# Quarter-weight sums by accumulating DMAs, the norm factor on the value branch, and small fp32 products as split float32r passes, in a two-layer hybrid trunk

## The chip, the cores and the metric

The kernel runs on one core of a Trainium2 chip. The metric is device microseconds of one execution, from the first instruction to the last; smaller is better. TensorE (PE) multiplies, VectorE (DVE), ScalarE (ACT) and GpSimd (POOL) work on SBUF and PSUM, and SyncE (SP) issues the loads.

## The reference

Two layers on one sequence of 512 tokens with 1024 features, in float32. Layer 0 mixes tokens by sliding-window attention with 16 query heads and 4 key heads, layer 1 by gated linear attention (GLA) with 4 heads. After each mixer stands a gated feed-forward network (FFN) of hidden width 2816. Every sub-layer reads an RMS norm, and so does the output.

```python
def rmsnorm(x, g):
    xf = xf * lax.rsqrt(jnp.mean(xf * xf, axis=-1, keepdims=True) + EPS)

def gla(h, w_in, w_gate, b_gate, norm_w, w_o):
    gk = jax.nn.log_sigmoid((ga @ w_gate + b_gate).astype(jnp.float32)) / B_GATE_NORM
    bcum = jnp.cumsum(gk.reshape(shp_k), axis=2)
    ...

def conv_ffn(h, w_up, conv_w, conv_b, w_down):
    u = h @ w_up
    gate, up = u[..., :D_FF], u[..., D_FF:]
    ...  # conv: causal, depthwise, width 3, on gate
    return (jax.nn.silu(conv) * up) @ w_down

for i in range(DEPTH):
    h = rmsnorm(x, mix_norm[i])
    y = swa_sink_attention(...) if i % 2 == 0 else gla(...)
    x = x + y
    x = x + conv_ffn(rmsnorm(x, ffn_norm[i]), ...)
return rmsnorm(x, final_norm)
```

## The kernel before

**Layout and products.** Activations lie with features on the 128 partitions and the 512 tokens in the free dimension (X is 8 tiles of 128x512). Each big product is computed in float32r, from operands that are split into a high part (a cast on ACT) and a low part (a subtraction on DVE), in three passes: high·high, low·high, high·low. The work on a weight is therefore: SP loads it raw (WRAW), ACT casts (WH, line 863), DVE subtracts (WL, line 1260), PE multiplies (line 444). A *unit* is 128 output columns, 24 matmuls of 128x512; there are four slots of WRAW, WH and WL that the units pass in turn. Each unit's four products come one after the other on PE, whose order is written out by hand, as is that of DVE, ACT, POOL and SP. Every engine works through its own list in order and waits on semaphores.

**FFN.** Each layer's FFN runs in two chunks of the hidden width (c0 with 6 pairs of 128-wide hidden tiles, c1 with 5), named L0c0, L0c1, L1c0 and L1c1 below. In the *up phase* of a chunk each hidden tile takes two units, one for the gate branch and one for the value branch. The norm's factor R (one number per token, spread over the partitions) is multiplied in afterwards: DVE takes the gate unit out of PSUM as GS<-PS,R (line 1294), ACT and DVE convolve (903, 1301, 1303), ACT applies SiLU, POOL multiplies the result with R (CV<-CV,R, line 1834, at each chunk's last tile line 1460 on DVE), and DVE multiplies with the value unit in PSUM (line 1311). DVE then adds pairs for a Strassen-like scheme (RW, lines 1319 to 1326), and ACT and DVE split those (AH, AL).

**Down phase.** The down projection multiplies in 7 products instead of 8 per round, 4 rounds per chunk (n counts rounds, r is the one within the chunk). A round's weights are the quarters W11, W12, W21, W22 and the sums Z1 = W21+W22, Z3 = W21+W11, Z2 = Z1+W11 and Z4 = Z2+W12. Each product is 18 (c0) or 15 (c1) matmuls of 128x256 (line 497). The products come in the order Z1, W11, W12, Z2, Z4, Z3, then W22 after Z1 of the next round; the last round has W11, W22, Z1, Z2, Z4, Z3, W12, W22. After a product DVE adds the bank to X (line 1393: `take`), each raw quarter or sum goes through ACT (937) and DVE (1348) for its high and low parts. For r = 0 the sums Z1 and Z3 come from a load of W21 and an accumulating DMA issued by POOL (line 1839, in all 8). For r = 1 to 3 DVE adds them: sum_z1 (line 1356) and sum_z3 (line 1363), from two raw buffers that SP fills, W21 after sum_z3 of the round before has read them, W22 after the low part of Z3 (line 329 and 333). DVE's list holds sum_z1 of the next round ahead of later takes.

**Norms.** Four RMS norms (st = 0 to 3) add squares over feature tiles on POOL (SS, line 1824) and sum over partitions on PE with a full fp32 product by a matrix of ones (mean_square, line 461). ACT takes the root (STD, 897), DVE the reciprocal (R, 1288). The product stands after the first unit that follows the norm. At layer boundaries DVE splits X into XH and XL (x_lo, line 1277).

**GLA start.** A small product GA gives 16 gate ranks; DVE scales them by R into GAT. Four gate logits (line 696), one per 128 tokens, are fp32 products of 48 rows, two after each of the units 1 and 2 of the GLA (unit j is `B_V + j`). ACT and DVE make GK of them (line 1668), and cumulate (line 705) after units 4 and 6 sums GK along the tokens.

Of the kernel before, what the change touches and what calls it, by code (L numbers as in the profile page):

```python
# [45 lines left out]
RANK = 16  # L46
# [44 lines left out]
def trunk(nc, xT, gains, w_qkv, sinks, rel_bias, w_o, w_bin, w_ga, w_gate, b_norm, w_bo, w_up, conv_w, conv_b,  # L91
          w_down0, w_down1, onehot, ident, causal, causal_pair, out, bias_rows):
    with ExitStack() as ctx:
# [37 lines left out]
        GA = place("GA", [P, KT_D, P], F32R)  # L131
        place_at[0] += 512 - 64
# [9 lines left out]
        ONES = place("ONES", [P, P])  # L142
        CONSTS = 11
# [97 lines left out]
        sq_ready, ss_ready = sem("sq_ready"), sem("ss_ready")  # L241
        ms_done, std_ready, r_ready = sem("ms_done"), sem("std_ready"), sem("r_ready")
# [9 lines left out]
        silu_ready, slr_ready, ah_ready, al_ready = sem("silu_ready"), sem("slr_ready"), sem("ah_ready"), sem("al_ready")  # L252
# [12 lines left out]
        plain = {name: sem(f"plain_{name}") for name in ("Z1", "Z3", "W11", "W12", "W22")}  # L265
        raw21_landed, raw22_landed = sem("raw21_landed"), sem("raw22_landed")
        added = {name: sem(f"added_{name}") for name in ("Z1", "Z3")}
        summed = {name: sem(f"summed_{name}") for name in ("Z1", "Z2", "Z3", "Z4")}
# [33 lines left out]
        def _(sp):  # L302
# [24 lines left out]
            def load_21(n):  # L327

                sp.dma_start(RAW21[:, 0:down_cols(n)], quarter(n, "W21")).then_inc(raw21_landed, 16)

            def load_22(n):

                sp.dma_start(RAW22[:, 0:down_cols(n)], quarter(n, "W22")).then_inc(raw22_landed, 16)

            def load_up(layer, chunk):
# [1674 lines left out]
```

## Time and profile before

| | us |
|---|---|
| median of 3 runs | 1113.72 (1111.28 to 1113.85) |
| the profiled execution, its own time | 1112.34 |
| its span | 1110.5 |
| TensorE busy | 1078.2 |
| VectorE busy | 765.6 |
| ScalarE busy | 490.3 |
| GpSimd busy | 158.5 |

The span reaches from the first to the last instruction in the trace; the execution's own time lies 1.8 us above it. TensorE's granted clock was 0.995 of full speed over the span. A busy time is the sum of an engine's instructions; TensorE is busy 97% of the span, so that what can be won without taking work from it is the remaining idle time, and a place where its clock was lower.

### The profile page before, as it was taken

How to read it: one execution, taken by the hardware profiler on the slowest of the kernel's cores; microseconds unless marked ns; L12 is line 12 of the kernel's file. 1: busy time of each engine (PE TensorE's matmuls, PEld its weight loads, DVE VectorE, ACT ScalarE, POOL GpSimd, SP SyncE). 2: the span in 40 equal slices, each digit the busy share in tenths (PEclk: the TensorE clock that was granted, in tenths of full speed). 3: DMA queues.
4: the chain of work that ended last, by engine and by line, in shares of the span. 5: the costliest groups of instructions: out<-in, count | busy, mean ns of one | idle time of the engine just before them, and what ended most of it. 6: DMA issues, size and time to landing. Idle time of an engine off the chain costs nothing.

```text
span 1110.5 us, 15662 instructions
## 1 busy us (share of the span) xinstructions
PE 1078.2 (97%) x5896; PEld 919.9 (83%) x5896; DVE 765.6 (69%) x1061; ACT 490.3 (44%) x755; POOL 158.5 (14%) x126
## 2 busy tenths in 40 slices
PE   6999999999999999989999999999999999999986
PEld 5888778888999888879788888878888999888886
DVE  4588666676986565998343656866676986565986
ACT  6366554443433334445652245444443433434442
POOL 6100030112000112012020221030112000112012
PEclk9999999999999999999999999999999999999998
DMA  6512032225242224241222211132225242224232
GB/s 193 157 59 74 22 112 95 94 94 169 88 146 100 95 95 154 73 141 64 76 77 95 81 52 58 59 112 95 94 94 171 86 155 92 95 94 155 72 117 88
DMA packets 39704, 112.38 MB, mean 101 GB/s; under 512 B 4769, under 2 KB 9537, under 8 KB 39650
## 3 DMA queue, kind: packets, MB, share of 16 engines
q1 hardware_dynamic: 34592, 106.45, 28.2%
q0 software_dynamic: 1152, 2.88, 1.6%
q10 hardware_dynamic: 3906, 2.31, 1.1%
q8 instruction: 36, 0.59, 0.2%
q14 instruction: 18, 0.15, 0.0%
HBM read 108.21 MB, written 2.88 MB: 100 GB/s over the span
## 4 chain that ended last, share of the span: by engine, by line
PE 43%; DVE 6%; ACT 2%; issue 1%; DMA 1%; POOL 0%; DVEq 0%; ACTq 0%; POOLq 0%
PE PS L444 33%; PE PS L497 6%; DVE WL L1260 1%; DVE DL_Z L1348 1%; PE PS L744 1%; ACT WH L863 1%; DVE DL_W L1348 1%; DVE X L1789 0%; PE PS L776 0%; PE PS L763 0%; DVE X L1393 0%; ACT SQ L893 0%; PE PS L747 0%; DVE DRAW_Z L1385 0%; DMA RAW<-w_down 0%
## 5 line engine op out<-in xcount | busy, mean ns | idle before, releaser
L444 PE MATMUL PS<-XH,WH 128*128 128x512 f32 x992 | 394.3, 397 | 8.7 <-DVE XL L1277 8.6
L444 PE MATMUL PS<-XH,WL 128*128 128x512 f32 x992 | 387.4, 391 | 0.0
L444 PE MATMUL PS<-XL,WH 128*128 128x512 f32 x992 | 387.1, 390 | 0.0
L444 PEld LDWEIGHTS PS<-XH,WH 128*128 128x128 f32 x992 | 186.9, 188 | 52.5 <-issue 11.4
L1260 DVE TENSOR_TENSOR WL<-WRAW,WH 128x1024 fp32r<-128x1024 f32 x137 | 193.4, 1412 | 51.5 <-ACT WH L863 50.8
L444 PEld LDWEIGHTS PS<-XL,WH 128*128 128x128 f32 x992 | 187.1, 189 | 39.2 <-issue 1.7
L444 PEld LDWEIGHTS PS<-XH,WL 128*128 128x128 f32 x992 | 186.8, 188 | 39.3
L863 ACT CAST WH<-WRAW 128x1024 fp32r<-128x1024 f32 x137 | 142.4, 1043 | 156.3 <-DMA WRAW<-w_up 99.5
L1834 POOL TENSOR_TENSOR CV<-CV,R 128x512 f32<-128x512 f32 x40 | 62.1, 1553 | 498.7 <-ACT CV L909 498.7
L497 PE MATMUL PS<-AH,DH_Z 128*128 128x256 f32 x352 | 99.5, 283 | 7.9 <-DVE X L1393 7.3
L1294 DVE TENSOR_TENSOR GS<-PS,R 128x512 f32<-128x512 f32 x44 | 30.4, 692 | 110.7 <-PE PS L444 110.5
L497 PE MATMUL PS<-AH,DL_Z 128*128 128x256 f32 x352 | 98.2, 279 | 0.0
L497 PE MATMUL PS<-AL,DH_Z 128*128 128x256 f32 x352 | 98.2, 279 | 0.0
L497 PE MATMUL PS<-AH,DH_W 128*128 128x256 f32 x264 | 73.7, 279 | 3.3 <-DVE X L1393 3.3
L497 PEld LDWEIGHTS PS<-AH,DH_Z 128*128 128x128 f32 x352 | 66.9, 190 | 10.0 <-DVE X L1393 8.5
L903 ACT ACTIVATE CV<-GS,CONVB,CONVW 128x512 f32<-128x512 f32 x44 | 36.0, 819 | 88.7 <-DVE GS L1294 88.7
L497 PE MATMUL PS<-AL,DH_W 128*128 128x256 f32 x264 | 73.2, 277 | 0.0
L497 PE MATMUL PS<-AH,DL_W 128*128 128x256 f32 x264 | 73.1, 277 | 0.0
L937 ACT CAST DH_Z<-DRAW_Z 128x768 fp32r<-128x768 f32 (+1 forms) x48 | 37.5, 782 | 76.7 <-DVE DRAW_Z L1356 49.0
L497 PEld LDWEIGHTS PS<-AL,DH_Z 128*128 128x128 f32 x352 | 66.9, 190 | 0.2
L497 PEld LDWEIGHTS PS<-AH,DL_Z 128*128 128x128 f32 x352 | 66.9, 190 | 0.0
L1824 POOL TENSOR_TENSOR SS<-SS,SQ 128x512 f32<-128x512 f32 x33 | 45.9, 1392 | 104.2 <-ACT SQ L893 101.5
(219 smaller groups left out, 1515.1 us busy)
## 6 DMA issues: line engine op xcount, KB each, us to landing
WRAW<-w_up SPq DMA_DIRECT2D x88, 512.0 KB, 3.2
WRAW<-w_bin SPq DMA_DIRECT2D x24, 512.0 KB, 3.2
DRAW_W<-w_down SPq DMA_DIRECT2D x24, 384.0 KB, 3.7
DRAW_W<-w_down SPq DMA_DIRECT2D x24, 320.0 KB, 3.4
WRAW<-w_qkv SPq DMA_DIRECT2D x11, 512.0 KB, 4.5
RAW<-w_down SPq DMA_DIRECT2D x12, 384.0 KB, 3.0
RAW<-w_down SPq DMA_DIRECT2D x12, 320.0 KB, 2.9
WRAW<-w_o SPq DMA_DIRECT2D x7, 512.0 KB, 3.2
```

Of the source, the lines that this page charges most:

```text
L444: last = mm(PS[:, bank], w[:, c:c + P], x[:, kb], start=start and n == 0 and w is wh and x is hi, stop=stop and n == len(kbs) - 1 and w is wl)
L497: last = mm(PS[:, bank, 0:TH], w[:, c], act_part[:, kb, x], start=start and kb == 0 and w is DH[name] and act_part is AH, stop=kb == PAIRS ...
L744: mm(PS[:, B4, c], EN[:, h, c], EP[:, h, c], start=True, stop=True)
L863: nc.scalar.copy(WH[s][:], WRAW[s][:]).then_inc(hi_ready, 1)
L903: A(CV[:, par], GS[:, par, 2:T + 2], ACT.Identity, bias=CONVB[:, layer, tile], scale=CONVW[:, layer, tile, 2]).then_inc(c0_ready, 1)
L937: nc.scalar.copy(DH[name][:, c], raw[:, c]).then_inc(down_hi[name], 1)
L1260: tt(WL[s][:], WRAW[s][:], WH[s][:].bitcast(F32), ALU.subtract).then_inc(lo_ready, 1)
L1294: tt(GS[:, par, 2:T + 2], PS[:, 2 * par], R[:], ALU.mult).then_inc(unit_evac, 2)
L1348: tt(DL[name][:, c], raw[:, c], DH[name][:, c].bitcast(F32), ALU.subtract).then_inc(down_lo[name], 1)
L1824: nc.gpsimd.tensor_tensor(SS[:], SS[:], SQ[:, par], ALU.add).then_inc(ss_ready, 1)
L1834: nc.gpsimd.tensor_tensor(CV[:, j], CV[:, j], R[:], ALU.mult).then_inc(slr_ready, 1)
```

## The change

- **Sums by DMA.** For every round, Z1 and Z3 are now a load of W21 (line 329 before) into a buffer and an accumulating DMA of W22 or W11 onto it, issued by POOL: 32 such DMAs instead of 8. DVE's 12 sum_z1 and 12 sum_z3 go. There are four buffers WSUM (over RW and GS, which are free in the down phase) for r = 1 to 3; SP queues the loads in another order: W21 for Z1 of the next round after the last convolution of the chunk, for Z3 of it and both sums of round 2 after the last low part of the activations, and for round 3 after the low parts of round 1's sums.
- **R on the value branch.** DVE takes the value unit out of PSUM as RW<-PS,R (`values`, new), which releases the bank, and multiplies with the SiLU in SBUF. POOL's CV<-CV,R and DVE's line 1460 go.
- **Lists of DVE and ACT.** The order at the end of the up phase, in the rounds, and around the norms is written anew. The six x_lo of a layer's end stood two to a round from round 1 on and now all stand in the last round.
- **Norm sums.** For st = 1, 2, 3 the sum over partitions is two float32r passes, of a high part SSH (ACT) and a low part SSL (DVE), and stands one unit later.
- **Gate logits.** Each is one float32r product of 128 rows in four blocks (WGR and GAT, split on POOL and DVE) instead of an fp32 product of 48 rows. The logits and what ACT and DVE make of them stand one unit later (after units 2 and 3); cumulate stays after units 4 and 6. Three more constants are loaded at the start.

```diff
+        def with_sum(n, name):
+            if n % 4 == 0:
+                return DRAW["Z1"] if name == "Z1" else Z3RAW
+            return WSUM[((3, 1) if name == "Z1" else (0, 2))[n % 2 == 0]]
...
+            def load_21(n, name):
+                sp.dma_start(with_sum(n, name)[:, 0:down_cols(n)], quarter(n, "W21"))\
+                    .then_inc(first_half[name, n % 2], 16)
 ...  # load_up
                 for j in range(last - SLOTS, last):
                     load(u0 + j, w_up[layer, j])
+                sp.wait_ge(conv_ready, FT * layer + F0[chunk] + 2 * PAIRS[chunk])
+                load_21(n + 1, "Z1")
                 sp.wait_ge(unit_done, u0 + last)
                 load_down(n, "W22")
-                sp.wait_ge(t_ready, FT * layer + F0[chunk] + 2 * PAIRS[chunk])
-                load_21(n + 1)
-                sp.wait_ge(al_ready, AL_LAYER * layer + AL_COUNT[chunk] + 2 * PAIRS[chunk] + 1)
-                load_22(n + 1)
 ...  # load_round
-                if r in (1, 2):
-                    sp.wait_ge(down_lo["Z3"], n + 1)
-                    load_22(n + 1)
+                if r == 1:
+                    sp.wait_ge(down_lo["Z1"], n + 1)
+                    load_21(n + 2, "Z1")
...
-                if r < 2:
-                    sp.wait_ge(summed["Z3"], later(n + 1))
-                    load_21(n + 2)
+                if r == 0:
+                    layer, chunk = n // 8, n // 4 % 2
+                    sp.wait_ge(al_ready, AL_LAYER * layer + AL_COUNT[chunk] + 2 * PAIRS[chunk] + 1)
+                    load_21(n + 1, "Z3")
+                    load_21(n + 2, "Z1")
+                    load_21(n + 2, "Z3")
+                if r == 1:
+                    sp.wait_ge(down_lo["Z3"], n + 1)
+                    load_21(n + 2, "Z3")
 ...  # mean_square, on PE
+                pe.wait_ge(ssl_ready, st)
+                mm(PS[:, B4], ONESR[:], SSH[:], start=True, stop=False)
+                mm(PS[:, B4], ONESR[:], SSL[:], start=False, stop=True).then_inc(ms_done, 1)
 ...  # GLA, on PE
-                mm(PS[:, B6 + t % 2], GAT[0:LO + RANK, t * P:(t + 1) * P], WG[0:LO + RANK, :],
-                   start=True, stop=True).then_inc(z_done, 1)
+                mm(PS[:, B6 + t % 2], GAT[:, t * P:(t + 1) * P], WGR[:], start=True, stop=True).then_inc(z_done, 1)
...
-                if 1 <= j <= 2:
-                    gate_logits(2 * j - 2)
-                    gate_logits(2 * j - 1)
+                if j == 0:
+                    mean_square(2)
+                if 2 <= j <= 3:
+                    gate_logits(2 * j - 4)
+                    gate_logits(2 * j - 3)
                 if j in (4, 6):
                     cumulate(j - 4)
 ...  # DVE
+            def values(layer, m, par):
+                dve.wait_ge(unit_done, UP[layer] + 2 * m + 2)
+                tt(RW[:, 3 * par:3 * par + 2], halves(PS[:, 2 * par + 1]), halves(R[:]), ALU.mult)\
+                    .then_inc(value_ready, 1)
 ...  # POOL
+                def add_quarter(n, name):
+                    onto, src = with_sum(n, name), "W22" if name == "Z1" else "W11"
+                    pool.wait_ge(first_half[name, n % 2], 16 * (n // 2 + 1))
+                    pool.dma_start(onto[:, 0:down_cols(n)], quarter(n, src), accum_op=ALU.add)\
+                        .then_inc(added[name, n % 2], 16)
```

**DVE at the border of an up phase and its down phase (layer 0, c0).** DL_Z_79 is the low part of Z2, DL_W_82 that of W12, DRAW_Z_65 the raw Z4, DL_Z_64 that of Z4, WSUM_124 the buffer with Z1 of round 1; RW<-PS,R is `values`, and X<-X,PS the takes. Before:

```order
L1311 TENSOR_TENSOR RW<-PS,CV 128x512
L1319 SCALAR_TENSOR_TENSOR RW<-RW 128x256
L1385 TENSOR_TENSOR DRAW_Z_65<-DRAW_Z_80,DRAW_W_83 128x768
L1301 SCALAR_TENSOR_TENSOR CV<-GS,CONVW,CV 128x512
L1303 SCALAR_TENSOR_TENSOR CV<-GS,CONVW,CV 128x512
L1330 TENSOR_TENSOR AL<-RW,AH 128x512
L1348 TENSOR_TENSOR DL_W_82<-DRAW_W_83,DH_W_81 128x768
L1348 TENSOR_TENSOR DL_Z_79<-DRAW_Z_80,DH_Z_78 128x768
L1460 TENSOR_TENSOR CV<-CV,R 128x512
```

Now, from the same place up to the first takes:

```order
L1331 SCALAR_TENSOR_TENSOR CV<-GS,CONVW,CV 128x512
L1333 SCALAR_TENSOR_TENSOR CV<-GS,CONVW,CV 128x512
L1368 TENSOR_TENSOR AL<-RW,AH 128x512
L1405 TENSOR_TENSOR DRAW_Z_65<-DRAW_Z_80,DRAW_W_83 128x768
L1385 TENSOR_TENSOR DL_W_82<-DRAW_W_83,DH_W_81 128x768
L1341 TENSOR_TENSOR RW<-PS,R 128x512
L1349 TENSOR_TENSOR RW<-RW,CV 128x512
...
L1413 TENSOR_TENSOR X<-X,PS 128x256
L1377 TENSOR_TENSOR AL<-RW,AH 128x768
L1385 TENSOR_TENSOR DL_Z_79<-DRAW_Z_80,DH_Z_78 128x768
```

The sum Z4 stands behind the last convolution, a take stands between the two last AL, and Z2's low part is the last of the phase instead of standing ahead of the last gated product.

**DVE in the last round of layer 0 (c1).** XL<-X,GAIN,XH is x_lo, DL_W_70 the low part of W22, WL_52 and WL_55 those of the GLA's first two units. Before:

```order
L1277 SCALAR_TENSOR_TENSOR XL<-X,GAIN,XH 128x512
L1393 TENSOR_TENSOR X<-X,PS 128x256
L1277 SCALAR_TENSOR_TENSOR XL<-X,GAIN,XH 128x512
L1393 TENSOR_TENSOR X<-X,PS 128x256
L1348 TENSOR_TENSOR DL_W_70<-DRAW_W_71,DH_W_69 128x640
L1393 TENSOR_TENSOR X<-X,PS 128x256
L1260 TENSOR_TENSOR WL_52<-WRAW_53,WH_51 128x1024
```

Now:

```order
L1301 SCALAR_TENSOR_TENSOR XL<-X,GAIN,XH 128x512
L1413 TENSOR_TENSOR X<-X,PS 128x256
L1301 SCALAR_TENSOR_TENSOR XL<-X,GAIN,XH 128x512 x2
L1413 TENSOR_TENSOR X<-X,PS 128x256
L1385 TENSOR_TENSOR DL_W_70<-DRAW_W_71,DH_W_69 128x640
L1301 SCALAR_TENSOR_TENSOR XL<-X,GAIN,XH 128x512
L1413 TENSOR_TENSOR X<-X,PS 128x256
L1284 TENSOR_TENSOR WL_52<-WRAW_53,WH_51 128x1024
L1301 SCALAR_TENSOR_TENSOR XL<-X,GAIN,XH 128x512
L1413 TENSOR_TENSOR X<-X,PS 128x256
L1301 SCALAR_TENSOR_TENSOR XL<-X,GAIN,XH 128x512
L1284 TENSOR_TENSOR WL_55<-WRAW_56,WH_54 128x1024
```

Six x_lo stand among the takes of this round instead of two.

**DVE at the start of the GLA.** R is followed by what makes GAT; GK are two gate steps, VTT a value unit taken out of PSUM. Before:

```order
L1288 RECIPROCAL R<-STD 128x512
L1663 TENSOR_TENSOR GAT<-PS,R 16x512 x2
L1688 TENSOR_TENSOR VTT<-PS,R 128x512
L1260 TENSOR_TENSOR WL_61<-WRAW_62,WH_60 128x1024
L1688 TENSOR_TENSOR VTT<-PS,R 128x512
L1260 TENSOR_TENSOR WL_52<-WRAW_53,WH_51 128x1024
L1668 SCALAR_TENSOR_TENSOR GK<-PS,GT 128x512 x2
```

Now:

```order
L1312 TENSOR_TENSOR SSL<-SS,SSH 128x512
L1318 RECIPROCAL R<-STD 128x512
L1688 TENSOR_TENSOR KS<-PS,R 128x512
L1691 CAST GAT<-KS 16x512 x4
L1694 TENSOR_TENSOR GAT<-KS,GAT 16x512
L1718 TENSOR_TENSOR VTT<-PS,R 128x512
L1284 TENSOR_TENSOR WL_61<-WRAW_62,WH_60 128x1024
...
L1284 TENSOR_TENSOR WL_55<-WRAW_56,WH_54 128x1024
L1698 SCALAR_TENSOR_TENSOR GK<-PS,GT 128x512 x2
```

The first two GK stand one value unit and one weight low part later, and the weight of unit 3 (WL_61) behind five more instructions.

## Rows read from the trace of the kernel before

**Rows 1.** The page, parts 1, 5 and 6: busy time, instruction groups, DMA landings.
```profile
PE 1078.2 (97%) x5896; PEld 919.9 (83%) x5896; DVE 765.6 (69%) x1061; ACT 490.3 (44%) x755; POOL 158.5 (14%) x126
...
L1834 POOL TENSOR_TENSOR CV<-CV,R 128x512 f32<-128x512 f32 x40 | 62.1, 1553 | 498.7 <-ACT CV L909 498.7
...
RAW<-w_down SPq DMA_DIRECT2D x12, 320.0 KB, 2.9
```

**Rows 2.** Waits of PE: engine, line, releaser; total us, times, longest.
```profile
PE PS L497 <- DVE X L1393: 10.6, 10, 2.5
PE PS L444 <- DVE XL L1277: 8.6, 3, 7.7
PE PS L461 <- POOL SS L1824: 1.6, 4, 1.0
```

**Rows 3.** The chain that ended last, in order of time: start, us.
```profile
588.60 32.69 PE PS L444 x144
...
891.58 43.17 PE PS L497 x378
```

**Rows 4.** Windows on PE: us, busy (x), PEclk, DMA share, GB/s.
```profile
292.71:351.60 58.89, 58.00 (x506) 1.00 0.41 135
460.41:517.13 56.72, 51.08 (x421) 0.97 0.38 121
498.09:501.50 3.41, 3.41 (x18) 0.50 0.71 285
875.78:934.59 58.81, 57.99 (x506) 1.00 0.41 135
1043.40:1095.01 51.61, 47.76 (x406) 1.00 0.33 103
```

**Rows 5.** Timeline of L1c1: start, us, engine, operation [idle before <- releaser].
```profile
1041.41 0.75 DVE L1303 SCALAR_TENSOR_TENSOR CV<-GS,CONVW,CV 128x512 f32<-128x512 f32 x1
...
1073.37 0.33 SPq L333 DMA_DIRECT2D RAW<-w_down  x1
...
1076.44 1.07 DVE L1356 TENSOR_TENSOR DRAW_Z<-RAW,RAW 128x640 f32<-128x640 f32 x1 [0.97 <-issue]
...
1077.89 0.39 PE L497 MATMUL PS<-AH,DH_Z 128*128 128x256 f32 x1 [1.47 <-DVE X L1393]
```

**Rows 6.** Groups of DVE by shape: busy us, mean ns, idle before.
```profile
L1393 DVE TENSOR_TENSOR X<-X,PS 128x256 f32<-128x256 f32 x112 | 46.3, 416 | 20.0 <-PE PS L497 19.6
...
L1294 DVE TENSOR_TENSOR GS<-PS,R 128x512 f32<-128x512 f32 x44 | 30.4, 692 | 110.7 <-PE PS L444 110.5
...
L1277 DVE SCALAR_TENSOR_TENSOR XL<-X,GAIN,XH 128x512 fp32r<-128x512 f32 x32 | 25.9, 824 | 14.9 <-ACT XH L892 12.7 <-ACT XH L878 2.3
...
L1348 DVE TENSOR_TENSOR DL_W<-DRAW_W,DH_W 128x640 fp32r<-128x640 f32 x24 | 19.7, 827 | 1.3 <-ACT DH_W L937 1.1
...
L1356 DVE TENSOR_TENSOR DRAW_Z<-RAW,RAW 128x640 f32<-128x640 f32 x6 | 7.2, 1205 | 3.8 <-issue 3.8
```

**Rows 7.** Line 1839, POOL's accumulating DMAs, 8 of them.
```profile
DMA to landing us min/median/max: 4.2/5.2/6.7
```

**Rows 8.** Timeline of the second norm (st = 1).
```profile
166.59 1.12 PE L461 MATMUL PS<-SS,ONES 128*128 128x512 f32 x2 [0.19 <-POOL SS L1824]
...
167.75 0.69 ACT L897 ACTIVATE STD<-PS,EPSC 128x512 f32<-128x512 f32 x1 [1.34 <-PE PS L461]
...
168.47 3.35 DVE L1288 RECIPROCAL R<-STD 128x512 f32<-128x512 f32 x1 [3.08 <-ACT STD L897]
...
172.53 1.21 DVE L1260 TENSOR_TENSOR WL<-WRAW,WH 128x1024 fp32r<-128x1024 f32 x1
```

**Rows 9.** Timeline of the gates in the GLA.
```profile
540.96 1.98 PE L696 MATMUL PS<-WG,GAT 48*128 48x512 f32 x4 [0.16 <-DVE GK L1668]
...
548.02 1.29 DVE L1668 SCALAR_TENSOR_TENSOR GK<-PS,GT 128x512 f32<-128x512 f32 x2 [2.56 <-ACT GT L1169]
...
554.79 1.95 PE L705 MATMUL PS<-CAUSAL,GK 128*128 128x128 f32 x16
```

More of the change, by code:

```diff
@@ L131, in trunk @@
         GA = place("GA", [P, KT_D, P], F32R)
+        ONESR = place("ONESR", [P, P], F32R)
+        ONES = ONESR[:].bitcast(F32)
+        SSH = place("SSH", [P, T], F32R, at=weights_at + 32 * KIB)
+        SSL = place("SSL", [P, T], F32R, at=weights_at + 34 * KIB)
+        WGR = place("WGR", [P, BH * HK], F32R, at=weights_at + 36 * KIB)
+        GA_ROWS = (0, LO, 2 * LO, 3 * LO)
         place_at[0] += 512 - 64
@@ L174, in trunk @@
         RW = place("RW", [P, 8, TH])
-        RAW21 = place("RAW21", [P, PAIRS[0] * P], at=place_at[0] - 32 * TH)
-        RAW22 = place("RAW22", [P, PAIRS[0] * P], at=place_at[0] - 20 * TH)
+        sums_at = place_at[0] - 32 * TH
         GS = place("GS", [P, 2, T + 2])
+        WSUM = [place(f"WSUM{i}", [P, PAIRS[0] * P], at=sums_at + 4 * i * PAIRS[0] * P) for i in range(4)]
+        assert sums_at + 16 * PAIRS[0] * P <= place_at[0]
         end_ffn = place_at[0]
@@ L264, in trunk @@
         t_ready, nt2_ready, gated_ready = sem("t_ready"), sem("nt2_ready"), sem("gated_ready")
[L265 to L268, printed above, removed]
+        plain = {name: sem(f"plain_{name}") for name in ("W11", "W12", "W22")}
+        first_half = {(name, r): sem(f"first_half_{name}_{r}") for name in ("Z1", "Z3") for r in range(2)}
+        added = {(name, r): sem(f"added_{name}_{r}") for name in ("Z1", "Z3") for r in range(2)}
+        summed = {name: sem(f"summed_{name}") for name in ("Z2", "Z4")}
         down_hi = {name: sem(f"down_hi_{name}") for name in PRODUCTS}
@@ L845, in spread @@
                     pe.wait_ge(diag_ready, t + 1)
-                    last = mm(PS[:, END_BANKS[half][1], j * P:(j + 1) * P], ONES[:], STD[:, t * P:(t + 1) * P],
+                    last = mm(PS[:, END_BANKS[half][1], j * P:(j + 1) * P], ONES, STD[:, t * P:(t + 1) * P],
                               start=True, stop=True)
@@ L962, in up_steps @@
                 odd_step(pairs - 2)
+                weight_hi(n, "Z1")
                 hi_unit(u0 + 4 * pairs - 1)
@@ L1030, in _ @@
             nc.scalar.copy(WARM[:, 0:1], EPSC[:])
+            nc.scalar.copy(ONESR[:], STD[:, 0:P]).then_inc(onesr_ready, 1)
             act.wait_ge(first_landed, 16)
@@ L1432, in up_steps @@
                 convolve(layer, f0, 0)
+                values(layer, f0, 0)
                 lo_unit(u0 + 4)
@@ L1526, in down_rounds @@
                     lo_unit(next_unit)
+                if st is not None:
+                    x_lo(st, 4)
                 take_z3(m)
+                if st is not None:
+                    x_lo(st, 5)
                 if next_unit is not None:
@@ L1659, in _ @@
             dve.wait_ge(small_set, 3)
-            for first in (0, LO):
+            link(tt(KS[:, 0], PS[:, B5], R[:], ALU.mult))
+            for first in GA_ROWS:
                 rows = slice(first, first + RANK)
-                last = tt(GAT[rows, :], PS[rows, B5], R[rows], ALU.mult)
-            last.then_inc(ga_ready, 1)
+                nc.vector.tensor_copy(GAT[rows, :], KS[rows, 0]).then_inc(gah_ready, 1)
+            dve.wait_ge(gah_ready, 4)
+            rows = slice(2 * LO, 2 * LO + RANK)
+            tt(GAT[rows, :], KS[rows, 0], GAT[rows, :].bitcast(F32), ALU.subtract).then_inc(ga_ready, 1)
             def log_gates(t):
@@ L1884, in _ @@
             pool.wait_ge(down_done, COUNT[7, "W22"])
-            nc.gpsimd.memset(GAT[0:32, :], 1.0).then_inc(small_set, 2)
+            nc.gpsimd.memset(GAT[:].bitcast(F32), 1.0).then_inc(small_set, 2)
             pool.wait_ge(small_set, 3)
+            nc.gpsimd.tensor_copy(WGR[:], WG[:]).then_inc(wgr_ready, 1)
+            pool.wait_ge(wgr_ready, 1)
+            low = slice(3 * LO, 4 * LO)
+            nc.gpsimd.tensor_tensor(WGR[low, :], WG[low, :], WGR[low, :].bitcast(F32), ALU.subtract).then_inc(wgr_ready, 1)
+            pool.wait_ge(wgr_ready, 2)
             for h in range(BH):
```

225 lines of the change are left out of this document (109 added, 116 removed).

## The prediction

> **What bounds the kernel now.** The page's first part comes first: TensorE is busy 97% of the span and no other engine over 69% [rows 1]. So PE is the bound, and the change can win in three ways only: less work on PE, less idle time of PE, or a higher clock. Second, the waits of PE say what its idle time is: 10.6 us wait for DVE's takes in the down phases, 8.6 for XL, 1.6 for the square sums [rows 2]; of the 8.6, 7.7 are one wait, the first of the program, which the change leaves. Third, the pitch of PE where nothing holds it: from the chain of waits, 32.69/144 = 0.227 us for a matmul of 128x512, so a unit of 24 takes 5.45 us, and 43.17/378 = 0.1142 us for one of 128x256 [rows 3]. Fourth, windows of the four down phases against that pitch [rows 4]. L0c0 and L1c0 hold 7x4x18 = 504 matmuls = 57.56 us and take 58.89 and 58.81: 1.3 us lost in each. L0c1 holds 420 = 47.96 and takes 56.72: 8.8 lost. L1c1 up to its last product holds 405 = 46.25 and takes 51.61: 5.4 lost. Together 16.7 us, the largest loss that the change touches.
>
> The cause stands in the timeline of L1c1 [rows 5]: SP issues W22 for the next sum at 1073.37, since only then Z3's low part has freed the buffer; DVE's sum_z1 can start at 1076.44; the take that stands behind it on DVE comes after, and PE, which waits for the bank, idles 1.47 us. DVE isn't full there; it stands at the head of its list. In L0c1 the same wait is longest (2.5 us of wait, [rows 2]), and right behind it the granted clock is 0.50 for 3.41 us, so at 1.2 instead of 2.4 GHz, in which 18 matmuls ran [rows 4]. At full clock these would have taken about half: 1.7 us lost.
>
> **Down phases.** DVE loses 12 sum_z1 (0.82 to 1.21 us) and its wait for W22; the sum is landed a round ahead. I counted PE's stalls from start to start of successive matmuls in the four phases: 13.2 us, and 1.7 for the clock, are 14.9 of the 16.7. The other 1.8 is spread and I leave it. What the new order leaves I worked out by walking DVE's list with the durations of [rows 6] (take 0.42, low part of a weight 0.83) against products of 15x0.1142 = 1.71 us. The low part of Z2 is now last in the up phase, behind the last AL: 0.35 us in each c0 (18 matmuls give more time), 0.45 in each c1: 1.6. In the last round of L0c1 six x_lo of 0.82 stand among the takes instead of two, 3.3 us more in a round of about 12 us where two low parts of GLA weights (1.2 each) also come: 0.8 of stall. After that round the last two x_lo come later: the small GA product wants the last XL 3.2 us after its start and gets it at about 4.3: 1.1, and 0.2 of waits around it. Residual 1.6+0.8+1.3 = 3.7. Down phases: -14.9+3.7 = **-11.2 us**.
>
> What hides the adds: the last convolution of L1c1 now ends about 0.8 us earlier than at 1042.16 [rows 5], since sum_z4 stands behind it; W21 is landed 2.9 us [rows 1] after its issue, so at about 1044.6; POOL's add lands 5.2 us after its own issue (4.2 to 6.7, [rows 7]): 1049.8 to 1051. DVE reaches the sum Z2, which reads it, at about 1051, and PE wants Z1 of round 1 after six products, 1043.40+6x1.71+0.6 = 1054.3, with its low part done at 1053.2. That is 1.1 us of slack, 1.6 in c0; the later sums have a round more or stand 1.6 to 3 us ahead. So I cost the adds at 0, with about 1.4 us of cover. Without it each of the first two sums of a chunk would cost its lateness.
>
> **R on the values.** 44 `values` of 0.69 (the row of GS<-PS,R, which has the same operands, [rows 6]) are 30.4 us more on DVE; POOL loses 62.1 us [rows 1]. DVE has two units, 10.9 us, for a hidden tile and works about 7; the bank is released earlier than before, since `values` doesn't wait for SiLU. On PE: 0. Here a rule bears on the row: weight low parts (two SBUF inputs) took 1.21 us alone [rows 8] and 1.41 on the mean, with POOL's multiplication beside many. The Trainium skill, "SBUF — State Buffer", section "Who interferes with whom", says that a DVE instruction with two SBUF inputs contends with a GpSimd one that reads SBUF; the trace agrees. By it DVE would also get back up to 0.2 us on each of some 88 low parts, which pays for half of `values`; PE doesn't wait there, so the sum stays.
>
> **Norm sums.** An fp32 mean square takes 0.97 us of PE, two float32r passes 0.45: 0.5 saved at each. PE also waited 0.4 us for the squares at each (the last part of the 1.6 in [rows 2]), and 0.6 to 0.7 for XL ahead of the two FFNs; with the order of now both are covered. Gains 1.4, 1.5 and 0.9. But now the low part of unit 3's weight stands behind R. From [rows 8]: the fp32 product ends at 167.71, STD starts 0.04 later, R 0.72 after that, and the low part behind R and GS ends at 173.74: 6.0 us after the product, 6.2 after PE's slot. PE wants it a unit later, 5.45. So a new stall of 0.8 at the two norms ahead of an FFN (st = 1 and 3): -0.6, -0.7, and -0.9 for st = 2. **-2.2 us**.
>
> **Gate logits.** Four logits took 2x1.91 = 3.8 us of PE's time; one float32r pass each is 4x0.227 = 0.9. PE -2.9. But the second pair of logits starts at 540.96, its GK is done at 549.31, 8.35 us later, and cumulate started at 554.79, two units and more behind [rows 9]. Now one unit (5.45), the values' turning (0.66) and the logits themselves (0.45) lie between: 6.6. The shorter logits let GK end up to 0.5 earlier: a stall of 1.45, between 1.0 and 2.3. The wait of the second pair for the first GK grows by 0.5, since DVE has 3 us more to do ahead of it (KS, four GAT copies, a subtraction; GK one value unit later). **-0.9 us**, at best -3.2.
>
> **Start and tail.** Three more constant loads on ACT, 0.5 us each, are 1.5 us against 1.5 us by which the constants landed ahead of PE's need; WGR's two POOL steps have two units of time. 0 to +0.2. I take 0.
>
> **Sum.** -11.2-2.2-0.9 = -14.3 us. From the profiled execution's own time, 1112.3-14.3 = 1098.0. That execution is 1.4 us under the median of the runs, so 1099.4; I say **1099 us**.
>
> **Rivals.**
> *The adds land late (slower).* In place: Z1 and Z3 of round 1 in each chunk, 8 sums. For: 32 adds instead of 8 rest on POOL's issue, which takes about 1 us each, and in the down phase they now run beside DVE's densest list, while the 8 measured ones (up to 6.7 us) ran in the up phase; W21 and the add have to follow each other. Against: up to the measured 6.7 the cover holds, and POOL has nothing else there. If each lands d us later than 5.2, PE loses 8x(d-1.4): 14.3 are used up at d = 3.2, so at a landing of 8.4 us, above all rows seen. At d = 4.2 the time is 1099.4+22 = 1122 us. The Trainium skill, the same section, has a rule that speaks for it: a VectorE copy or cast in a two-port mode locks GpSimd out, and with it the building of DMA descriptors, while a tensor_tensor doesn't, which it marks as inferred. DVE's down phase is nearly all tensor_tensor, so by it the adds keep their time; no row here shows an add in a down phase. Chance 0.08.
>
> *The stalls only move.* DVE stays the engine that PE waits for: takes late behind low parts instead of behind sums. For: DVE's idle time in a down phase is small, and the x_lo pile-up is real. Against: the wait at the sums is a wait for a DMA, not for DVE's work, and 12 sums go. If half of the 14.9 comes back in another place, -14.3+7.5 = -6.8: 1106.5 us. If all but the work on PE (1.4+2.9) does, 1109. Chance 0.14.
>
> *The clock falls in a new place.* It fell after a wait of 2.5 us and not after waits of 1.5 (the window of L1c1 shows 1.00, [rows 4]). The stall at cumulate (up to 2.3) or the pile-up in L0c1, if it is over 2 us instead of 0.8, could bring it down again: 1.2+1.7 us more each, 1102 us. Chance 0.18.
>
> *Better than walked.* The new stalls (0.8 twice, 1.45, 3.7) come from a walk that adds each wait in full; if half aren't there, -18: 1095.5 us. Chance 0.18.
>
> *It doesn't do what it says*: no room, since the sums of DVE and the fp32 products are gone from the lists.
>
> The forecast itself, within 2.5 us of 1099, has 0.42. The **range** 1092 to 1109 leaves out the late adds and the ends of the other cases, some 1.5 in 10. A measurement of this kernel tells 0.3%, 3.3 us, from no change. Faster by more: 0.42+0.18+0.18 and most of the moved stalls, 0.10: 0.88, less a little for what I haven't seen: 0.85. Same: 0.07. Slower: 0.08.
>
> **What would show it.** In the four windows of the down phases: 57.56 and 47.96 us plus under 1.5 each, and clock 1.00. In the waits of PE: L497 for takes down from 10.6 to under 3; new rows for the weight's low part at the FFN's unit 3 (0.8, twice) and for GK ahead of cumulate (1.45). Adds landing under 7 us in the down phases. On DVE 44 `values` of about 0.69, on POOL some 60 us less. The prediction is wrong if PE waits in the first round of a chunk for Z1's or Z3's parts (late adds), if takes still hold PE for over 6 us (stalls moved), or if a window shows 0.50 again.

## The result, and the profile after

The changed kernel takes 1105.4 us (median of 4 runs, 1102.78 to 1106.14) against 1113.78 before: ratio 0.9921, 95% interval 0.9899 to 0.9943. It is faster, by 8.4 us where 14.3 were forecast; the time lies inside the range (1092 to 1109), 6.4 us above the value. The profiled execution took 1102.78 us, 9.6 less than that of before.

The page after, part 1 (busy time of each engine), part 3 (the queue of POOL's DMAs: packets, MB, share of 16 engines) and a group of part 5:

```profile
PE 1073.4 (97%) x5892; PEld 919.3 (83%) x5892; DVE 750.3 (68%) x1086; ACT 493.2 (45%) x759; POOL 124.1 (11%) x114
...
q0 software_dynamic: 4608, 11.54, 5.9%
...
L958 ACT CAST DH_W<-DRAW_W 128x768 fp32r<-128x768 f32 (+1 forms) x48 | 36.8, 779 | 46.3 <-DMA DRAW_W<-w_down 46.0
```

PE's own work fell by 4.8 us. POOL's queue moves 11.5 MB instead of 2.9. And ACT idles 46 us for plain quarters that haven't landed (before, ACT waited 17.0 us for the loads of line 325). The waits of PE, beside [rows 2]:

```profile
PE PS L456 <- DVE XL L1301: 8.0, 2, 7.7
PE PS L514 <- DVE X L1413: 2.5, 5, 0.7
PE PS L514 <- DVE DL_Z L1385: 1.6, 3, 0.7
PE PS L456 <- DVE WL L1284: 1.3, 2, 0.7
...
PE PS L721 <- DVE GK L1698: 0.9, 1, 0.9
```

A row of the kernel before that [rows 2] leave out:

```profile
PE PS L497 <- DVE DL_Z L1348: 0.6, 2, 0.3
```

Waits for takes fell from 10.6 to 2.5 us, and the new rows that the prediction named are there: WL at the FFNs' fourth unit and GK ahead of cumulate. The wait for DL_Z, now 1.6 us instead of 0.6, it didn't name. By this view alone the down phases should have gained 7.1 us and more. The windows of the four down phases (columns as in [rows 4]) say otherwise; the fifth row is a stretch of the first:

```profile
291.72:351.83 60.11, 58.97 (x505) 1.00 0.60 167
460.65:512.61 51.96, 50.41 (x422) 1.00 0.61 166
868.80:927.90 59.10, 58.41 (x505) 1.00 0.61 170
1036.71:1085.60 48.89, 47.84 (x407) 1.00 0.54 143
300.00:310.00 10.00, 10.00 (x87) 1.00 0.98 256
```

Their sum is 220.1 us after and 226.0 before: 6.0 gained, where the prediction's terms for these windows (-14.9, and 2.4 of residual) make 12.5. Over the matmuls' own time they lie by 2.6, 4.0, 1.5 and 2.6 us, where it had said under 1.5 each. L0c0 is longer than before (60.11 against 58.89). The rest of the difference lies outside: the first down phase starts 1.0 us earlier (291.72, 292.71), and the stretch from L0c1's end to L1c0's start takes 356.2 instead of 358.7 us, 2.5 less.

The chain of waits through L0c0, start and us:

```profile
291.88 4.25 PE PS L514 x36
296.14 0.02 issue
296.16 0.42 DVE X L1413
296.59 0.87 DVE AL L1377
297.45 0.87 DVE DL_Z L1385
298.32 0.34 DVE X L1413
298.67 0.04 issue
298.71 15.12 PE PS L514 x126
```

and the timeline at the second place where PE is held:

```profile
318.87 0.96 DVE L1394 TENSOR_TENSOR DRAW_Z<-WSUM,DRAW_W 128x768 f32<-128x768 f32 x1 [1.65 <-DMA DRAW_W<-w_down]
319.75 0.95 DVE L1385 TENSOR_TENSOR DL_Z<-WSUM,DH_Z 128x768 fp32r<-128x768 f32 x1
...
320.85 0.36 PE L514 MATMUL PS<-AH,DH_Z 128*128 128x256 f32 x1 [0.67 <-DVE DL_Z L1385]
```

At 298.7 PE waits for the second of two takes, between which the last AL and Z2's low part stand on DVE. At 320.85 it waits for the low part of Z1 of round 2. That stands on DVE behind the sum Z2 of round 2 (line 1394), which waited 1.65 us for a load, the plain W11 of that round. From 300 to 310 us the DMA engines were 98% busy. It is so in every chunk: the view of these loads (line 336) counts four such waits of the sum, 3.6 us. W11 of round 2 was issued at 311.73. The row of the waits, and the time to landing of that load, after and before, from the views of the DMA issues at that moment:

```profile
DVE DRAW_Z L1394: 3.6, 4
...
DRAW_W<-w_down SPq DMA_DIRECT2D x1, 384.0 KB, 7.0
...
DRAW_W<-w_down SPq DMA_DIRECT2D x1, 384.0 KB, 3.6
```

In the four chunks it took 7.0, 5.9, 6.5 and 5.2 us, before 3.3 to 3.6. So the load is slow; it isn't issued late (313.03 before).

### The profile page after: what moved, and what is told of

Read it like the earlier page. It is cut to its first block, busy times and chain, and to the rows that moved or that the text cites. A ratio compares the mean times of both kernels' runs of the same rounds, so it can differ in the third digit from the quotient of the medians.

```text
span 1101.0 us, 15596 instructions
## 1 busy us (share of the span) xinstructions
PE 1073.4 (97%) x5892; PEld 919.3 (83%) x5892; DVE 750.3 (68%) x1086; ACT 493.2 (45%) x759; POOL 124.1 (11%) x114
## 4 chain that ended last, share of the span: by engine, by line
PE 87%; DVE 6%; ACT 2%; DMA 2%; POOL 1%; issue 1%; SPq 0%; DVEq 0%; POOLq 0%
PE PS L456 65%; PE PS L514 16%; DMA DRAW_W<-w_down 2%; PE PS L624 1%; POOL SS L1854 1%; DVE R L1318 1%; PE PS L642 1%; DVE WL L1284 1%; PE PS L632 1%; DVE X L1413 1%; DMA X<-xT 1%; PE PS L762 1%; DVE DL_Z L1385 1%; DVE XL L1301 1%; DVE X L1819 0%
## 5 line engine op out<-in xcount | busy, mean ns | idle before, releaser
L1284 DVE TENSOR_TENSOR WL<-WRAW,WH 128x1024 fp32r<-128x1024 f32 x137 | 176.1, 1285 | 23.5 <-ACT WH L881 22.6
L1413 DVE TENSOR_TENSOR X<-X,PS 128x256 f32<-128x256 f32 x112 | 46.7, 417 | 34.3 <-PE PS L514 34.0
L1854 POOL TENSOR_TENSOR SS<-SS,SQ 128x512 f32<-128x512 f32 x33 | 49.9, 1511 | 71.3 <-ACT SQ L911 68.6
L958 ACT CAST DH_W<-DRAW_W 128x768 fp32r<-128x768 f32 (+1 forms) x48 | 36.8, 779 | 46.3 <-DMA DRAW_W<-w_down 46.0
```

What stands on the lines that cost most here:

```text
L958: nc.scalar.copy(DH[name][:, c], raw[:, c]).then_inc(down_hi[name], 1)
L1284: tt(WL[s][:], WRAW[s][:], WH[s][:].bitcast(F32), ALU.subtract).then_inc(lo_ready, 1)
L1413: tt(x, x, PS[:, SETS[n % 2][bank], 0:TH], op).then_inc(x_taken, 1)
L1854: nc.gpsimd.tensor_tensor(SS[:], SS[:], SQ[:, par], ALU.add).then_inc(ss_ready, 1)
```

## The experiments

Times are medians, with the ratio to the kernel before and its interval. The kernel before took 1114.1 to 1115.2 us in these sessions, 1113.8 in that of the result, so that medians of different sessions compare to about 1 us. Each is an edit of the changed kernel unless another is named. The *excess* of a wait is the time from the start of one matmul to the start of the next, less what it takes without a wait.

**1. Two loads queued later.** In SP's list, in `load_round`:

```diff
                 if r == 0:
                     load_21(n + 1, "Z3")
                     load_21(n + 2, "Z1")
-                    load_21(n + 2, "Z3")
                 if r == 1:
+                    load_21(n + 1, "Z3")
+                    sp.wait_ge(down_lo["Z1"], n + 1)
+                    load_21(n + 2, "Z1")
```

(that of Z1 stood ahead of the round's plain loads).

> The changed kernel, with two of the loads of W21 queued later: Z3's of round 2 behind round 1's plain loads, Z1's of round 3 with it. Theory (traffic): in the changed kernel W11 of round 2 lands late because four W21 loads and four accumulating DMAs occupy the DMA engines (share 0.98 from 300 to 310 us); sum Z2 of round 2 waits for it, and PE waits at that round's Z2 and at what follows, 1.2, 1.5, 0.8 and 0.9 us in the four chunks, 4.4 us in all. Then those waits fall below 0.2 each, and the time falls by 3.5 to 4.4 us, to about 1101. Rival (DVE's list is full there anyway): the loads land earlier, the wait at Z2 of round 2 stays within 0.2 us, time 1105. Second rival: the sums that are queued later arrive late in turn, with a new wait of PE at Z3 of round 2 or Z1 of round 3 of over 0.5 us in each chunk, and time 1105 or more.

Measured 1106.44 us (0.9929, 0.9907 to 0.9951). The first half of the theory holds: from 299.88 to 309.88 the DMA share is 0.76 instead of 0.98, W11 of round 2 lands in 2.9 to 3.8 us in all four chunks, and PE's waits at the start of round 2 in the c0 phases go (1.1 and 1.0 us of excess come later, from the Z3 of round 2 on). But the second rival is right about the whole: things come late in turn, and in both c1 phases PE waits 2.1 us ahead of the Z2 of round 2. The timeline of L1c1 in this run:

```profile
1065.12 2.64 DVE L1384 TENSOR_TENSOR DL_Z<-DRAW_Z,DH_Z 128x640 fp32r<-128x640 f32 x1
...
1064.87 0.88 POOL L1864 DMA_DIRECT2D WSUM<-w_down  x1 [0.36 <-POOL SS L1850]
1065.43 1.64 POOL L1853 TENSOR_TENSOR SS<-SS,SQ 128x512 f32<-128x512 f32 x1
...
1071.89 0.38 PE L513 MATMUL PS<-AH,DH_Z 128*128 128x256 f32 x1 [2.02 <-DVE X L1412]
```

and the window behind the wait:

```profile
1071.89:1074.40 2.51, 2.51 (x15) 0.66 0.68 221
```

A low part of 0.83 us [rows 6] took 2.64, while POOL issued an add and summed squares: adds and square sums stand in one list of POOL, and the later adds bring both into the stretch where DVE makes these low parts. After the 2 us of wait the mean granted clock is 0.66, so that a part of the stretch ran at 1.2 GHz, as after the long wait of before [rows 4]. (The theory named the place wrongly: PE's wait at the start of round 2 is at Z1, as the timeline above shows.)

**2. The first two takes ahead.** At the end of `up_steps` on DVE (the call of `take_z1` at the start of `down_rounds` goes):

```diff
                 last_lo(layer, chunk, kb, 2, 4)
+                take_z1(n)
                 take_w11(n)
-                last_lo(layer, chunk, kb, 4, 7)
                 weight_lo(n, "Z2")
+                last_lo(layer, chunk, kb, 4, 7)
```

> The changed kernel, with DVE's list at the end of the up phase in another order: AL (two blocks), take of Z1, take of W11, low part of Z2, AL (three blocks). Theory: PE's wait ahead of the first Z2 of each chunk (0.63 and 0.85 us, with what follows 0.74, 0.97, 0.74, 0.97, 3.4 us in all) is for two takes, of which Z1's stood behind the last AL and the low part of Z2; both now stand ahead, so the waits go below 0.15 and the time falls by 3 to 3.4 us, to about 1102. Rival: the last AL is what limits, since Z2's last block reads it; then the wait moves into the middle or the end of the product and the sum stays within 0.5 us of 3.4; time 1105.

Measured 1106.14 us (0.9924, 0.9907 to 0.9940): no gain, though the waits at the first Z2 are gone in all four chunks. Neither theory had this: PE is earlier at the next place that binds. DVE's sum Z2 of round 2, and PE behind it:

```profile
318.74 0.96 DVE L1394 TENSOR_TENSOR DRAW_Z<-WSUM,DRAW_W 128x768 f32<-128x768 f32 x1 [2.41 <-DMA DRAW_W<-w_down]
...
320.71 0.36 PE L514 MATMUL PS<-AH,DH_Z 128*128 128x256 f32 x1 [1.42 <-DVE DL_Z L1385]
```

In the changed kernel the same two began at 318.87 and 320.85, behind waits of 1.65 and 0.67 us. What PE won at 298.7 it waits the longer for W11. That load was issued 0.9 us earlier than in the changed kernel, at 310.84, and took 7.8 instead of 7.0 us: in this stretch the loads set the pace.

**3. A low part ahead of the norm.** On DVE (on ACT the cast likewise, ahead of the root; the old place, in `up_steps`, is kept for c1 alone):

```diff
                 lo_unit(u0 + 2)
-
+                lo_unit(u0 + 3)
                 inverse_rms(st)
```

> The changed kernel, with the high and low part of the weight of an FFN's fourth unit made ahead of the norm's root and reciprocal instead of behind them. Theory: PE's wait of 0.83 us at that unit, once in each layer, goes; nothing behind it moves, since DVE idled there for the root. Time 1.6 us less: 1103.8, which the timing alone can hardly tell; the two waits in the trace decide. Rival: the weight isn't landed in time, or the norm starts later by 1.2 us, and PE waits at the norm's sum instead, the same 0.8 us.

Measured 1102.97 us (0.9904, 0.9875 to 0.9933). Both waits for WL (1.3 us in the view above) are gone and no other came at the norms; L0c0 starts 0.8 us earlier. The theory holds.

**4. Cumulate a unit later.** On PE, ACT and DVE, `if j in (4, 6)` becomes `if j in (5, 7)`, with the heads' numbers kept.

> The changed kernel, with the sums along the tokens (cumulate), and what ACT and DVE make of them, one unit later: after units 5 and 7. Theory: PE's wait of 1.09 us ahead of the first of them goes, since the last gate step then has two units; time 1.1 us less. Rival: what is made of the second sums is then late for the keys and queries, whose first is needed one unit after, with a wait of 0.5 us or more at the queries' units, and no gain.

Measured 1104.09 us (0.9912, 0.9893 to 0.9931). The wait of 0.9 us for GK is gone from the view, and queries and keys show none. The theory holds; the timing alone doesn't tell 1 us.

**5. Z3 of rounds 1 to 3 by DVE.**

```diff
+            def sum_z3(n):
+                dve.wait_ge(first_half["Z3", n % 2], 16 * (n // 2 + 1))
+                dve.wait_ge(plain["W11"], 16 * (n + 1))
+                c = slice(0, down_cols(n))
+                onto = with_sum(n, "Z3")
+                tt(onto[:, c], onto[:, c], DRAW["W11"][:, c], ALU.add).then_inc(summed["Z3"], 1)
```

called ahead of each low part of the next W11; ACT's cast of Z3 waits for it, and POOL adds only Z1 there.

> The changed kernel, with W11 added onto the landed W21 by DVE for Z3 of rounds 1 to 3 (12 additions in place, 0.82 to 0.95 us each), so that 12 of the 32 accumulating DMAs go, and with them 4.3 of 11.5 MB that POOL's queue moves. Theory (traffic: what the DMA engines must move between the last unit of an up phase and the second round is the bound, and a transfer that is only queued elsewhere comes late elsewhere): the DMA share from 300 to 310 us falls below 0.9, W11 of round 2 lands in under 5 us, PE's waits around the second and third round, 4.4 us in the four chunks, fall to under 1.5, time 1102. Rival (DVE's list): the three additions a chunk delay takes as sum_z3 did before the change, the waits of PE stay over 4 us, time 1105 or more.

Measured 1101.97 us (0.9889, 0.9873 to 0.9906). The queues of SP (q1) and POOL (q0) from 289 to 326 us, in the changed kernel:

```profile
q1 hardware_dynamic: 1728, 4.72, 39.0%
q0 software_dynamic: 864, 2.36, 35.4%
```

and in this one POOL's queue, and its window of ten us:

```profile
q0 software_dynamic: 432, 1.18, 19.4%
```

```profile
299.97:309.97 10.00, 9.73 (x86) 1.00 0.81 230
```

In L0c0 DVE no longer waits for W11, which lands in 3.8 us; over the four chunks two waits of 1.8 us are left of four of 3.6. But the rival holds half: the three additions make the take of Z3 late, and PE waits ahead of W22, 0.4 to 0.9 us in seven of eight places. The four windows of its profile sum to 221.1 us, no less than 220.1; so the 3.4 us in the medians are not shown by the two profiled executions, and this run alone doesn't settle what the traffic costs.

**6. Experiments 2 to 5 together.**

> All of: Z3's additions of rounds 1 to 3 on DVE, the first two takes of a chunk ahead of the last AL with Z2's low part, the fourth weight's low part ahead of the norm, cumulate one unit later. If the traffic was what swallowed the gain of the takes, both now show: under the changed kernel's 1105.4 by 3 (traffic), 3.4 (first takes), 1.6 (weight) and 1.1 (cumulate), so about 1096. Rival: PE that comes earlier to the second round meets the loads again, as with the takes alone, and only 1.6 + 1.1 + about 2 come, 1101.

Measured 1098.01 us (0.9852, 0.9836 to 0.9868), between the two. With less traffic the takes do show: in both c0 one wait of 0.25 us is left. And yet these phases take 59.71 us each, longer than the 58.89 and 58.81 of the kernel before, which waited 1 us and more in each:

```profile
290.74:350.45 59.71, 59.63 (x505) 1.00 0.50 149
...
865.04:924.75 59.71, 59.63 (x505) 1.00 0.50 149
```

PE is busy throughout. So the matmuls themselves are slower.

**7. `values` made twice.** In `values`, the multiplication once more into the same rows, behind a semaphore of its own.

> The changed kernel, with each of the 44 multiplications of the value unit by R made twice, one behind the other: 0.7 us more on DVE for each hidden tile, 31 us in all. My reading, that the multiplication costs nothing since DVE has 10.9 us for a tile and works about 8: the up phases between the down phases stay at 108.93 us, and only the last tile of each chunk, which PE waits for at the first Z2, costs up to 0.7, so up to 3 us in four chunks. Rival: DVE is nearly full in the up phases too, and they grow by over 2 us each, 10 us or more in all.

One run: 1102.63 us. The up phase of L0c1, all engines, in the changed kernel and in this one:

```profile
351.83:460.65 108.82, 108.82 (x483) 90.10 (x481) 72.41 (x99) 42.65 (x51) 1.73 (x2) 1.00 0.32 103
```

```profile
351.49:460.31 108.82, 108.82 (x482) 90.13 (x481) 78.41 (x108) 42.77 (x51) 1.73 (x2) 1.00 0.32 102
```

DVE works 78.4 instead of 72.4 us and PE takes the same 108.82. The multiplication costs nothing in the up phases: shown by doubling it. At their end it does cost a little: the excess ahead of the first Z2 is 0.3 us larger in both c1 (1.27 instead of 0.97), and the same in c0.

**8. The take of Z3 earlier.** On the kernel of 6: `take_z3` of rounds 0 and 1 directly behind `sum_z3`.

> The combined kernel, with DVE's take of Z3 of rounds 0 and 1 ahead of the low part of the next W11 (and in round 0 ahead of the sum Z4). What is left of waits in its down phases is ahead of W22, 0.25, 0.66 and 0.19, 0.25, 0.66 and 0.82 us, and these are for that take. If waits are what the down phases have to lose, the time falls by 2.5 us to about 1095.5. Rival (pitch): without the waits the matmuls go at 117.8 ns throughout, in each phase, so that a phase takes 503 x 0.1178 = 59.3 or 419 x 0.1178 = 49.4 us and more; the 2.5 us come where the pitch was 117.8 already, and nothing can come below these two.

Measured 1098.76 us (0.9862, 0.9846 to 0.9879): nothing gained over 6 that the runs can tell. The rival on the pitch is right in c0. The chain through L0c0 is now a single piece, 504 matmuls without a wait:

```profile
290.89 59.36 PE PS L515 x504
```

59.36/504 = 0.1178 us, where [rows 3] have 0.1142. No wait is left in this phase, so at this pitch no other list of DVE makes it shorter.

**9. and 10. One matmul of another width.** On the kernel of 8, ahead of the product W11 of each chunk's first round (four widths for the four chunks, 64, 128, 192, 256 in one run and 32, 96, 160, 224 in the other):

```diff
+                if name == "W11" and n % 4 == 0:
+                    extra = (64, 128, 192, 256)[n // 4]
+                    mm(PS[:, bank, 0:extra], DH[name][:, 0:P], AH[:, 0, x, 0:extra], start=True, stop=True)
```

> The kernel with the third take moved, with one more matmul ahead of the second product of each chunk, of 64, 128, 192 and 256 columns in the four chunks (it writes where the product then begins, so that nothing is changed). Theory: the two pitches, 113.3 and 117.8 ns, are two ways in which matmuls and weight loads fall in step, each of which keeps itself until something breaks the row; then the matmul of another width changes the pitch to 113.3 in one chunk or more, for the rest of the chunk or up to the next wait, worth up to 2.2 us in c0 and 1.8 in c1; the one of 256 columns is like its neighbours and changes nothing. Rival: the pitch follows the traffic of the DMA queues or of the other engines; then no chunk changes by more than 0.3 us.

> The same with 32, 96, 160 and 224 columns. Theory: as above, another set of widths, of which some bring 113.3. Rival: none does.

One run each: 1096.71 and 1098.10 us. The chain through L0c0 with 64 columns:

```profile
290.89 2.12 PE PS L518 x18
293.01 0.03 PE PS L512
293.04 55.19 PE PS L518 x486
```

18 matmuls at 0.1178, the extra one, and then 486 at 55.19/486 = 0.1136 us. The phase went from 59.24 to 57.23 us between its first and last matmul, at the same DMA share and the same lists. 96 columns did the same in L0c1 up to its first wait, 192 in L1c0 for about half of it; 32, 128, 160, 224 and 256 didn't (each of the eight in one chunk). So a single matmul of another width changes the pitch, as the theory forecast, and traffic is out as a cause; that matmuls and weight loads fall in step, the theory's reason, is not shown.

**11. The widths that worked.** 64 columns in c0, 96 in c1, on the kernel of 8.

> The kernel with the third take moved, with the additional matmul of 64 columns in both chunks c0 and of 96 in both c1, the widths that gave 113.3 ns in the first of each. Theory (the step is a matter of the columns ahead, the same in both layers): both c0 go from 59.24 to about 57.2 us, both c1 start at 113.3 instead of 117.8 up to their first wait, about 0.8 to 1 us each; time 5 to 6 us less in the profile, about 1093.5 in the median. Rival: what a width does differs from layer to layer; then only layer 0 gains, 3 us, 1095.7.

Measured 1095.40 us (0.9824, 0.9811 to 0.9838), 3.4 under the kernel of 8, by medians of different sessions. The four windows:

```profile
290.89:348.23 57.34, 57.34 (x506) 1.00 0.56 156
457.05:508.77 51.72, 49.30 (x423) 1.00 0.53 149
862.88:920.59 57.71, 57.68 (x506) 1.00 0.54 155
1029.41:1078.89 49.48, 47.61 (x407) 1.00 0.48 123
```

Both c0 gained (59.35 and 59.36 before it), the same in both layers; both c1 didn't in the end (51.94 and 47.88 before it): they start at the better pitch and wait the longer for DVE and loads. This version is 1.8% faster than the kernel before, and the fastest of all.

**12. Z1's low part ahead of the waiting sum.** On the changed kernel, in `down_rounds`:

```diff
                     take_z2(m)
+                    if m == n + 1:
+                        weight_lo(m + 1, "Z1")
                     sum_z2(m + 1)
                     if m == n + 1:
-                        weight_lo(m + 1, "Z1")
                         take_z4(m)
```

> The changed kernel, with the low part of Z1 of round 2 ahead of the sum Z2 in DVE's list instead of behind it. The earlier runs left open whether the late W11 costs time because PE needs it then, or because DVE stands at the head of its list for it while PE waits for Z1's low part and for takes that stand behind. If it is the list: PE's waits at Z1 of round 2 (0.84, 0.78, 0.02 and 0.46 us of excess) go, what stands behind the sum (the takes of Z4 and Z3) still waits, and 1.5 to 2 us are gained, 1103.5. If W11 itself is needed then: PE waits as long one or two products later, at W22 or W11 of that stretch, and the time stays at 1105.

Measured 1104.21 us (0.9897, 0.9880 to 0.9914). The waits at Z1 of round 2 are gone in all four chunks, but PE waits a product later for the take of Z3 (0.80 us of excess in L0c0), and in L0c1 and L1c0 1.4 to 1.6 us at Z3 of round 1, which needs the take of Z2; that stands behind the low part of W22, another late load. Its four windows sum to 222.0 us, no less than 220.1. So both are true: DVE stands at the head of its list for a load, and moving one instruction past the place only moves PE's wait, as long as the loads come late.

## Why the prediction was right in direction and mis-sized

**Cause and removal: right.** The waits behind sum_z1 went, L0c1 and L1c1 gained 4.8 and 2.7 us, and no window of the changed kernel shows the lower clock. (The clock's share of the 14.9 is 1.5 us and not 1.7: in L0c1 of the kernel before 15 matmuls start 0.213 us apart instead of 0.113.) The lower clock came back in experiment 1 after a wait of 2.02 us, but in experiment 3 a wait of 2.05 us was followed by 1.00: a wait of this length can bring it, and doesn't always.

**Norms and gates: the mechanism right, the sum 1.7 us better than forecast.** The timeline at the fourth unit and at cumulate:

```profile
176.06 1.22 DVE L1284 TENSOR_TENSOR WL<-WRAW,WH 128x1024 fp32r<-128x1024 f32 x1
177.33 0.50 PE L456 MATMUL PS<-XH,WH 128*128 128x512 f32 x1 [0.67 <-DVE WL L1284]
...
548.55 0.71 PE L721 MATMUL PS<-CAUSAL,GK 128*128 128x128 f32 x4 [0.93 <-DVE GK L1698]
```

From start to start of matmuls the excess is 0.83 us (0.8 said), twice, and 1.09 (1.45, between 1.0 and 2.3). Norms, gates and the small GA product, where PE waited 0.75 instead of 1.3, together gave 3.5 us where 1.8 were forecast; 0.9 of the 1.7 are the smaller waits at cumulate and GA, the rest wasn't traced. Experiments 3 and 4 removed both waits.

**R on the values at 0: right,** by experiment 7, but for the 0.3 us at the end of c1. The weight low parts got faster, 1285 instead of 1412 ns on the mean of 137, and as said PE has nothing of it: the up phase of L0c1 takes 108.82 us, before 108.81.

**The adds at 0: the step that failed,** in a way that neither the term nor the first rival had. The rival asked whether an add lands too late for its own sum. They do land later:

```profile
L1865 POOL DMA_DIRECT2D WSUM<-w_down x24: 853/874/1007, 293.0 to 1061.0; - x24
...
DMA to landing us min/median/max: 4.1/6.5/9.2
```

with 5.2 us before [rows 7], so over the 7 us that the prediction named as the limit; but Z1's cover held: PE waits for no sum in the first round. POOL's issue isn't longer, also beside DVE's full lists (868 to 1018 ns before for Z1, 1135 to 1214 for Z3). The trace agrees here with the Trainium skill, "SBUF — State Buffer", section "Who interferes with whom", which infers that a tensor_tensor doesn't hold up the building of descriptors. In c1 POOL did have something else to do there, against what the prediction said: the square sums of the next norm, 1.3 to 1.9 us each. What was late was another transfer: the plain W11 of round 2. In L0c0 the four loads of W21 ahead of it had landed by 309.5, but of the four adds, which wait for those loads, two were still under way when it was issued at 311.73: they were issued at 306.74 and 309.88 and landed 6.6 and 6.4 us later. I had priced the adds by their own landing and not by what they take from the 16 DMA engines: by the two queues' rows, 2.36 MB of adds took 35.4% of a time in which 4.72 MB of loads took 39.0%, 1.8 times as much per byte. The excess from start to start around the second and third round is 1.2, 1.5, 0.8 and 0.9 us, 4.4 in all. Experiments 1 and 5 show that it is traffic: with loads and their adds moved, or 12 adds gone, W11 lands in 2.9 to 3.8 or 3.8 to 4.8 us, and the wait for it goes in L0c0. Experiments 2 and 12 show that it binds: what PE gains ahead of it, or on DVE's list at it, is lost right there or a product on; with the adds gone (experiment 6) the gain of experiment 2 shows.

**Residual of the first Z2: mis-sized.** 0.35 and 0.45 us were for Z2's low part alone. PE waits there for two takes, counted, and the take of Z1 stands behind that low part. Measured 0.74 and 0.97 with the matmul behind it, 3.4 in all instead of 1.6 (the kernel before had 0.1 and 0.75 at this place, which the 14.9 hold). Experiment 2 removed it. The x_lo of L0c1's last round cost 0.7 us (0.8 said).

**The pitch: a step I didn't see.** I took 0.1142 us as the pitch "where nothing holds it". It is a mix: matmuls of 128x256 go at 113.3 or at 117.8 ns, and after a wait either can follow. The kernel before was mostly at 113.3: its phases begin at 117.8 and change behind one of their first waits. So part of what I counted as loss may have paid for itself. The changed kernel, with fewer waits, spent 1.2 us more than 113.3 would take in L0c0 and 4.2 us in all (2.1 before; summed over all intervals under 200 ns). So of the 12.5 us, 4.4 (traffic), 1.8 (first Z2) and 2.1 (pitch) are missing, 8.3; 1.4 us more than I counted came from short waits that went. That leaves 6.9 where 6.5 are missing; most of the difference is the interval right behind a wait, some 0.19 us, which stands in the 4.4 and in the pitch's sum as well.

**What was luck.** The norms and gates gave 1.7 us more than forecast, which hid a quarter of the 6.5 us that the down phases missed; the range would have held without it. And one profile tells the down phases to some 2 us only. Experiments 3, 4 and 7 leave their lists as they are, but for the doubled multiplication; their four windows sum to 221.7, 222.3 and 219.7 us, with some 8, 6 and 5.5 us of excess where the changed kernel's profile, its fastest run, has 4.4, and 1.8, 4.1 and 1.8 us of pitch where it has 4.2. So 4.4 us is the least that these four profiles show around the late loads, and the account of the 12.5 us above is that of one profile.

The rival "the stalls only move", at 0.14, came nearest (1106.5), with the wrong mover: it had DVE's work, and it was loads.

**Open.** Why the pitch has two values, and which width leads to which. Whether the 3.4 us of experiment 5 over the changed kernel are all of traffic: runs of one kernel differ by 3 us, and pitch and waits both differ between profiles of the same lists, as above. No experiment here fixed either from run to run.

## What to carry to other kernels

A transfer that replaces an engine's work is priced three times: by its own landing, by what it takes from the DMA engines in the stretch where it runs, and by which other load then lands late. Take the pitch of the bound engine from a stretch without any wait, and look at its spread: if there are two, waits can cost less than they show, and removing them can gain less. When a removed wait gains nothing, look for the next place that binds before blaming the edit.

## What the runs showed of the hardware that was not expected

- Matmuls of 128x256 float32r, each with its own weight load, keep one of two pitches for tens of us, 113.3 or 117.8 ns at granted clock 1.00 (486 in 55.19 us, 504 in 59.36). A wait, or one matmul of 64 columns, can change it; one of 256 or 128, in one chunk each, didn't.
- An accumulating DMA took 1.8 times as much DMA-engine time per byte as a plain load in the same 37 us, and 1.9 times in experiment 5, with half the adds.
- A subtraction of two SBUF operands on DVE, 0.82 us alone, took 2.64 us beside POOL's square sums and its DMA issue, and 1.92 in L1c1 of the changed kernel beside a square sum of 1.56 us alone. In the c0 phases there, where POOL issues adds and sums nothing, no low part of a quarter is longer than 0.96 (0.95 alone): it is the sums and not the issue.
